# Gated DeltaNet mixer: the decay matrices of all four heads by two matmuls and two exps per chunk, instead of two matmuls and one exp per head

## The diff under test

Each chunk gets a second tile, LHg2, beside LHg. One matmul over 512 columns makes the matrices Dm of all four heads, another one those of Dt; each is followed by an exp over 512 elements, and each half of the result is multiplied by its mask. One multiply makes kt for all heads. All this is issued ahead of the first unit, and the per-head instructions for it are gone; the first yield of a unit stays. The new tiles lie in the upper half of hT, which nothing else uses at this point. All eight matrices are under one key, kEE.

```diff
--- before.py
+++ after.py
@@ -1140,6 +1140,10 @@
     LHg = big(k, 0)[:, 0:512].rearrange("p (h s) -> p h s", h=4)
     EE = big(k, 0)[:, 512:768].rearrange("p (a s) -> p a s", a=2)
     EE2 = big(k, 1)[:, 0:256].rearrange("p (a s) -> p a s", a=2)
+    hTf = k.hT[:, 4:8, :].bitcast(F32)
+    EEall = hTf[:, 0:2, :].rearrange("p a (h s) -> p (a h) s", s=128)
+    LHg2 = hTf[:, 2, :].rearrange("p (h s) -> p h s", h=4)
+    kEE, kL2 = ("gdn", "EEall"), ("gdn", "LHg2")
     KV = big(k, 1)[:, 512:1024]
     VBKB = bfv(k, 2)[:, 0:512].rearrange("p (a h x) -> p a h x", a=2, h=4)
     b14 = bfv(k, 14)
@@ -1204,27 +1208,39 @@
                     out=LHg, in0=mu.unsqueeze(1).to_broadcast([128, 4, 128]),
                     in1=c["gt"][:, ch, d * 4:(d + 1) * 4].unsqueeze(2).to_broadcast([128, 4, 128]), op=ALU.mult),
                     reads=["masks", "gdn_gt"], writes=[("gdn", "LHg")])
+                P.op("dve", lambda e, ch=ch, d=d, ml=ml: e.tensor_tensor(
+                    out=LHg2, in0=ml.unsqueeze(1).to_broadcast([128, 4, 128]),
+                    in1=c["gt"][:, ch, d * 4:(d + 1) * 4].unsqueeze(2).to_broadcast([128, 4, 128]), op=ALU.mult),
+                    reads=["masks", "gdn_gt"] + kHT, writes=[kL2])
+                psDm, pkDm = k.psn()
+                P.op("pe", lambda e, psDm=psDm, ml=ml: e.matmul(psDm[:, :], lhsT=ml, rhs=LHg.rearrange("p h s -> p (h s)"), start=True, stop=True),
+                     reads=["masks", ("gdn", "LHg")], writes=[pkDm])
+                P.op("act", lambda e, psDm=psDm: e.activation(out=EEall[:, 0:4, :], in_=psDm[:, :].rearrange("p (h s) -> p h s", h=4), func=AF.Exp),
+                     reads=[pkDm] + kHT, writes=[kEE])
+                psDt, pkDt = k.psn()
+                P.op("pe", lambda e, psDt=psDt, mu=mu: e.matmul(psDt[:, :], lhsT=mu, rhs=LHg2.rearrange("p h s -> p (h s)"), start=True, stop=True),
+                     reads=["masks", kL2], writes=[pkDt])
+                P.op("act", lambda e, psDt=psDt: e.activation(out=EEall[:, 4:8, :], in_=psDt[:, :].rearrange("p (h s) -> p h s", h=4), func=AF.Exp),
+                     reads=[pkDt], writes=[kEE])
+                for kind in range(2):
+                    P.op("dve", lambda e, kind=kind, d=d: e.tensor_tensor(
+                        out=EEall[:, kind * 4:(kind + 1) * 4, :], in0=EEall[:, kind * 4:(kind + 1) * 4, :],
+                        in1=M2[:, d, kind * 128:(kind + 1) * 128].unsqueeze(1).to_broadcast([128, 4, 128]), op=ALU.mult),
+                        reads=[kEE, "masks2"], writes=[kEE])
+                P.op("dve", lambda e, col=col: e.tensor_tensor(
+                    out=kt[:, :, :], in0=KV[:, 0:256].rearrange("p (h x) -> p h x", h=4),
+                    in1=EEall[:, 4:8, col:col + 1].to_broadcast([128, 4, 64]), op=ALU.mult),
+                    reads=[("gdn", "KV"), kEE], writes=[("gdn", "kt", hq) for hq in range(4)])
+
                 def unit(h, d=d, s=s, jj=jj, ch=ch, ts=ts, ml=ml, mu=mu, col=col):
                     b, pr = h % 2, h // 2
                     bs = slice(b * 64, (b + 1) * 64)
                     u = d * 4 + h
-                    ee = EE if h % 2 == 0 else EE2
-                    kee = ("gdn", "EE", h % 2)
+                    kee = kEE
                     at = attT[h]
                     kat = ("gdn", "att", h)
                     kn = big(k, S + 2 + pr)
                     qn = big(k, S + 0 + pr)
-                    psD, pkD = k.psn()
-                    P.op("pe", lambda e, psD=psD, h=h, ml=ml: e.matmul(psD[:, 0:128], lhsT=ml, rhs=LHg[:, h, :], start=True, stop=True),
-                         reads=["masks", ("gdn", "LHg")], writes=[pkD])
-                    P.op("pe", lambda e, psD=psD, h=h, ml=ml: e.matmul(psD[:, 128:256], lhsT=LHg[:, h, :], rhs=ml, start=True, stop=True),
-                         reads=["masks", ("gdn", "LHg")], writes=[pkD])
-                    P.op("act", lambda e, psD=psD, ee=ee: e.activation(out=ee, in_=psD[:, 0:256].rearrange("p (a s) -> p a s", a=2), func=AF.Exp),
-                         reads=[pkD], writes=[kee])
-                    P.op("dve", lambda e, ee=ee, d=d: e.tensor_tensor(out=ee, in0=ee, in1=M2[:, d, :].rearrange("p (a s) -> p a s", a=2), op=ALU.mult),
-                         reads=[kee, "masks2"], writes=[kee])
-                    P.op("dve", lambda e, h=h, ee=ee, col=col: e.tensor_scalar(out=kt[:, h, :], in0=KV[:, h * 64:(h + 1) * 64], scalar1=ee[:, 1, col:col + 1], scalar2=None, op0=ALU.mult),
-                         reads=[("gdn", "KV"), kee], writes=[("gdn", "kt", h)])
                     par = h % 2
                     AM, ATM = AMb[par], ATMb[par]
                     XR, XP = XRb[par], XPb2[par]
@@ -1236,14 +1252,14 @@
                     psK, pkK = k.psn()
                     P.op("pe", lambda e, psK=psK, kn=kn, bs=bs, ts=ts: e.matmul(psK[:, 0:128], lhsT=kn[bs, ts], rhs=kn[bs, ts], start=True, stop=True),
                          reads=[bigkey(S + 2 + pr)], writes=[pkK])
-                    P.op("dve", lambda e, psK=psK, ee=ee, Yb=Yb, ch=ch, u=u: e.scalar_tensor_tensor(
-                        out=Yb, in0=psK[:, 0:128], scalar=c["beta"][:, ch, u:u + 1], in1=ee[:, 0, :], op0=ALU.mult, op1=ALU.mult),
+                    P.op("dve", lambda e, psK=psK, Yb=Yb, ch=ch, u=u, h=h: e.scalar_tensor_tensor(
+                        out=Yb, in0=psK[:, 0:128], scalar=c["beta"][:, ch, u:u + 1], in1=EEall[:, h, :], op0=ALU.mult, op1=ALU.mult),
                         reads=[pkK, kee, "gdn_beta"], writes=[kY])
                     yield
                     psQ, pkQ = k.psn()
                     P.op("pe", lambda e, psQ=psQ, bs=bs, ts=ts, pr=pr: e.matmul(psQ[:, 0:128], lhsT=k.hT[bs, 2 + pr, ts], rhs=k.hT[bs, pr, ts], start=True, stop=True),
                          reads=kHT, writes=[pkQ])
-                    P.op("dve", lambda e, psQ=psQ, ee=ee, at=at: e.tensor_tensor(out=at, in0=psQ[:, 0:128], in1=ee[:, 1, :], op=ALU.mult),
+                    P.op("dve", lambda e, psQ=psQ, at=at, h=h: e.tensor_tensor(out=at, in0=psQ[:, 0:128], in1=EEall[:, 4 + h, :], op=ALU.mult),
                          reads=[pkQ, kee], writes=[kat])
                     first = (d == 0 and s == 0 and jj == 0 and h == 0 and l == 0 and g == 0)
                     if first:
```

## What the kernel has to compute

```python
gc = jnp.cumsum(g.reshape(bsz, H, nc, C), axis=-1)
diff = gc[..., :, None] - gc[..., None, :]
decay = jnp.where(incl, jnp.exp(jnp.where(incl, diff, 0.0)), 0.0)
a_mat = jnp.where(strict, jnp.einsum('bhncd,bhnsd->bhncs', kb, k) * decay, 0.0)
sol = lax.linalg.triangular_solve(a_mat + jnp.eye(C, dtype=a_mat.dtype), rhs, ...)
attn = jnp.where(incl, jnp.einsum('bhncd,bhnsd->bhncs', q, k) * decay, 0.0)
...
s = (s * jnp.exp(g_last)[..., None]
     + jnp.einsum('bhcd,bhce->bhde', k_i * jnp.exp(g_last - gc_i)[..., None], v_new))
```

## Where the time went without the edit

| what | value |
|---|---|
| time before, median of 2 runs | 7460.78 us (7458.34 to 7463.23) |
| profiled execution | 7444.73 us, span 7443.2 us |
| spans of the 8 cores | 7371.7 to 7443.2 us |
| PE busy | 4881.0 us (66%) |
| PEld busy | 3080.3 us (41%) |
| DVE busy | 3197.7 us (43%) |
| ACT busy | 2324.3 us (31%) |
| POOL busy | 244.0 us (3%) |
| mean granted TensorE clock, core 0 | 0.764 |

### One profiled run, no edit

How to read it: one execution, slowest core, us unless ns; L and a number is a source line. 1 busy time by engine, 2 the same in 40 slices (tenths; PEclk the granted TensorE clock), 3 DMA queues, 4 the chain that set the end, 5 groups by cost and what they waited for, 6 DMA issues and landing times.

```text
span 7443.2 us, 89154 instructions; the slowest of 8 cores (7371.7 to 7443.2 us)
## 1 busy us (share of the span) xinstructions
PE 4881.0 (66%) x22969; PEld 3080.3 (41%) x22969; DVE 3197.7 (43%) x8485; ACT 2324.3 (31%) x6144; POOL 244.0 (3%) x148
## 2 busy tenths in 40 slices
PE   3444377776974367777785446777687536777778
PEld 1113155554322245555343224555433223555533
DVE  3344444444225444444323444444423444444432
ACT  1122333333213233333322323333322323333322
POOL 1100000000000000000010000000010000000000
PEclk9966587777776577777897667777798857777789
DMA  5510000001321000000343100000043200000034
GB/s 173 174 43 12 26 2 2 2 2 40 106 84 35 15 13 2 2 2 1 96 133 118 32 24 1 1 18 1 1 123 98 72 12 13 1 18 1 1 82 122
DMA packets 459212, 316.96 MB, mean 43 GB/s; under 512 B 38204, under 2 KB 449694, under 8 KB 458720
## 3 DMA queue, kind: packets, MB, share of 16 engines
q1 hardware_dynamic: 458720, 311.26, 14.7%
HBM read 297.97 MB, written 13.12 MB: 42 GB/s over the span
## 4 chain that ended last, share of the span: by engine, by line
PE 50%; DVE 23%; ACT 12%; issue 11%; DMA 3%; DVEq 1%; ACTq 0%; SPq 0%; POOL 0%; POOLq 0%
PE pz_ps L1277 7%; PE pz_ps L1279 4%; PE pz_ps L704 4%; PE pz_ps L683 4%; PE pz_ps L687 4%; PE pz_ps L518 4%; DVE sb_BIG L558 3%; PE pz_ps L1303 3%; PE pz_ps L1313 2%; PE pz_ps L658 2%; DVE sb_BIG L1224 1%; DVE sb_BIG L1255 1%; PE pz_ps L1265 1%; PE pz_ps L1316 1%; DVEq L127 1%
## 5 line engine op out<-in xcount | busy, mean ns | idle before, releaser
L1277 PE MATMUL pz_ps<-sb_BIG 128*128 128x256 f32 x1536 | 617.9, 491 | 63.4 <-ACT sb_BIG L1270 46.7
L1288 DVE TENSOR_TENSOR sb_BIG<-sb_BIG,pz_ps 128x128 f32<-128x128 f32 x1024 | 294.3, 287 | 644.0 <-ACT sb_BIG L1281 575.9
L1279 PE MATMUL pz_ps<-sb_BIG 128*128 128x256 f32 x1536 | 549.0, 445 | 0.0
L296 POOL CAST sb_wb<-sb_stg 128x2048 bf16<-128x2048 f32 (+2 forms) x136 | 235.1, 1728 | 6860.4 <-DMA sb_stg<-w_out 2135.8
L518 PE MATMUL pz_ps<-sb_hT,sb_wb 128*128 128x512 bf16 x1536 | 376.9, 410 | 102.9 <-ACT sb_BIG L534 45.9
L1277 PEld LDWEIGHTS pz_ps<-sb_BIG 128*128 128x128 f32 x1536 | 323.1, 241 | 247.6 <-issue 202.0
L1279 PEld LDWEIGHTS pz_ps<-sb_BIG 128*128 128x128 f32 x1536 | 359.6, 234 | 71.7
L1290 DVE TENSOR_TENSOR sb_BIG<-sb_BIG,pz_ps 128x128 f32<-128x128 f32 x1024 | 294.3, 287 | 191.2 <-ACT sb_BIG L1282 118.0
L683 PE MATMUL pz_ps<-sb_hT,sb_wb 128*128 128x512 bf16 x1408 | 359.1, 401 | 19.6 <-ACT sb_hT L502 19.6
L687 PE MATMUL pz_ps<-sb_hT,sb_wb 128*128 128x512 bf16 x1408 | 352.9, 396 | 0.0
L692 DVE TENSOR_TENSOR sb_BIG<-sb_BIG,pz_ps 128x512 bf16<-128x512 f32 x176 | 121.1, 688 | 500.8 <-PE pz_ps L687 489.2
(11 more groups left out here) (309 smaller groups left out, 9085.8 us busy)
## 6 DMA issues: line engine op xcount, KB each, us to landing
sb_stg<-w_mod SPq DMA_DIRECT2D x48, 1024.0 KB, 7.1
sb_stg<-w_in SPq DMA_DIRECT2D x48, 1024.0 KB, 6.1
sb_stg<-w_gate SPq DMA_DIRECT2D x88, 512.0 KB, 4.0
sb_stg<-w_up SPq DMA_DIRECT2D x88, 512.0 KB, 5.3
sb_stg<-w_down SPq DMA_DIRECT2D x64, 704.0 KB, 4.7
sb_stg<-w_out SPq DMA_DIRECT2D x16, 1024.0 KB, 6.9
sb_BIG<-dftF SPq DMA_DIRECT2D x16, 512.0 KB, 3.8
sb_BIG<-dftI SPq DMA_DIRECT2D x16, 512.0 KB, 3.6
```

The source lines that it names most:

```text
L296: P.op(ceng, lambda e, b=b, s=s, nel=nel: e.tensor_copy(out=k.wb[b][:, 0:nel], in_=k.stg[s][:, 0:nel]), reads=rk, writes=[("wb", b)])
L1277: P.op("pe", lambda e, psA2=psA2, XR=XR, XP=XP, cur=cur: e.matmul(psA2[:, 0:256], lhsT=XR[cur][:, 0:128], rhs=XP[cur], start=True, stop=True),
L1279: P.op("pe", lambda e, psB2=psB2, XR=XR, XP=XP, cur=cur: e.matmul(psB2[:, 0:256], lhsT=XP[cur][:, 0:128], rhs=XR[cur], start=True, stop=True),
L1288: P.op("dve", lambda e, psA2=psA2, XP=XP, cur=cur, nxt=nxt: e.tensor_tensor(out=XP[nxt][:, 128:256], in0=XP[cur][:, 128:256], in1=psA2[:, ...
```

## A guess before measuring

A chain of short steps across TensorE, ScalarE and VectorE was taken to pace the 64 chunks. 2.6 us lost at the head, 1.6 saved in the middle: 7461 + 64 = 7525 us; predicted 7522, range 7445 to 7590.

## Measured

Slower: a run takes 1.2% more time than it did.

The changed kernel took 7545.92 us, the median of 11 runs (7539.44 to 7727.79), against 7494.34 us for ten runs of the kernel before (7426.04 to 7642.63). The ratio is 1.0117 with a 95% interval of 1.0071 to 1.0163: 1.2% slower, about 87 us, by the interval 53 to 121. Medians here are of all runs, but ratios are worked out from the fast runs alone, those in which neither die ran over 1% longer than the other at a lower clock, so a ratio is not the quotient of two medians.

The account below looks back on a forecast made before the run.

Parts of the forecast that it names:

- Direction and size of the whole: Whole kernel: 1.0 us lost per chunk, 64 us in all, 7522 us; chance 0.88 for within 2%.
- The start: Head of a chunk, LHg to first product with K: a longer chain, that product read 2.6 us later.
- One key for both halves: Head of a chunk: both mask multiplies, 0.69 us each, wait for the second exp, ending near 2752.1.
- The middle: Units 2 and 3 have their decay matrices ready; product with K at 2771.5, not 2773.18, 1.6 us saved.
- The back: Rest of a chunk after the middle: given no term; the clock was only said to move time either way.
- The rival, a shorter lull that keeps the clock up: Middle of a chunk: clock stays up through following matmuls, 1.0 us won per chunk on balance, 7397 us.
- A longer lull: Head of a chunk: TensorE's lull gets longer, so the clock may move the time; no size given.

## Review

### Why the prediction came out right, and where a step of it was mis-sized

Main cause of the measured outcome: the changed kernel puts the decay matrices of all four heads, in full-width steps that wait for each other, ahead of the first head's first product with K. That start of a chunk grew from 4.41 to 7.56 us, 3.15 us, while the middle of the chunk (up to the K product of heads 2 and 3) and its back (up to the next chunk) together gave back 0.77. The balance of 2.39 us over 64 chunks is 153 us in the trace.

Where the 3.15 us lie, in the mean of the 64 chunks on core 0:

| mean us | LHg to the first decay matmul | from there to the last exp | from there to the first K product |
|---|---|---|---|
| before | 0.93 | 2.14 | 1.33 |
| changed | 0.93 | 3.88 | 2.74 |
| steps moved, but narrow | 0.94 | 3.79 | 1.34 |
| wide for two heads, old places | 0.93 | 2.15 | 1.81 |
| changed, a key for each half | 0.94 | 3.81 | 1.93 |

More matmuls ahead of the first head cost 1.7 us, wide or narrow. The width costs 1.4 more, behind the last matmul: exp, multiplies and kt of all heads are left to do there, where narrow steps leave those of one head.

- **Direction and size of the whole.** Forecast were 7522 us and a loss of about 0.8%; measured were 7545.92 us and a ratio of 1.0117 (1.0071 to 1.0163). Direction and time came out, but the forecast loss of a chunk did not: 1.0 us was forecast, 2.39 measured. That the time still came within 24 us is luck. The forecast added its loss to 7461 us, the median of two runs, while seven of 19 later runs of the same kernel took 7380.8 to 7387.1 us; in the profiled execution of before (7444.73 us) the difference lay outside the chunks, as in one stretch of 973 us where six cores took 922 to 926. A base some 80 us high made up for a loss that was 89 us too small over 64 chunks. On the die that lost nothing between the stages the medians differ by 148 us, which is what the chunks say.

- **The start, forecast 2.6 us longer, was 3.15 longer.** The mechanism was as forecast: two matmuls of 512 columns at half clock, then the second exp, then both masks, then kt, then the product. The terms were too small. In one chunk the second exp began 3.91 us after the first matmul, where 3.45 was reckoned; and the two multiplies took 1.49 us, with 0.10 ahead of kt, where 1.38 was reckoned. The forecast's own terms add up to 2753.9 on its time axis, where it put 2754.1.

- **One key for both halves.** Forecast was that both multiplies wait for the second exp. The trace shows VectorE idle for 4.26 us until that exp. With a key for each half, and nothing else altered in what is computed or in its order, the start fell by 0.89 us and the period by 1.09, from 55.31 to 54.22 us. This bookkeeping makes up nearly half of the loss; the data need no such wait.

- **The middle, forecast 1.6 us shorter (1.7 by its own times), was 1.12 shorter.** In one chunk the product came 1.06 us behind ScalarE's copy, where 0.53 was reckoned from rows at full clock; 0.50 was granted there. The same move with the narrow steps of before shortened the middle by 1.52 us (21.78 to 20.26). The wide steps kept 0.4 of it from the changed kernel. In its middle TensorE was granted half clock for 7.41 us on core 0 (6.84 to 6.91 on cores 2 to 7), with the narrow steps for 5.07 (4.76 to 4.95 there).

- **The back, forecast unchanged, was 0.35 us longer.** Its instructions are the same, and its time at half clock went from 11.83 to 14.28 us. The forecast had only named the clock as something that may move the time either way, and put no sum on it. The place of the loss fits the clock. In 24 of the 60 chunks on core 0 (those with the fewest VectorE instructions in the back) the first 7.2 us behind the K product of heads 2 and 3 take the same time in both kernels, and the changed one is 0.76 us behind 5 us later; there the clock rises later, with 0.57 granted in the tenth us against 0.94. In 22 others, with four more VectorE instructions there, a later rise cost under 0.1 us. With narrow steps the back took 26.85 us against 26.73. So the 0.35 us of the back go with the clock, and at most about 0.4 of the middle; no run changed the clock alone.

- **The rival, a shorter lull that keeps the clock up and makes the kernel faster, didn't come about.** Heads 2 and 3 did find their matrices ready, but the back was granted less of the clock and not more: TensorE also lost the four matmuls that had stood in the middle. That this missing work brings the clock down earlier is open. The kernels that moved the work have the most half clock in the back (14.28, 13.62 with narrow steps, 14.17 with two keys), those with the steps of before the least (11.83, and 11.88 with VectorE held up), but wide steps for two heads at the old places, where nothing left the middle, have 12.78. No run put other work in its place.

- **A longer lull is not shown to be the reason either.** With VectorE held up for 3.78 us ahead of the first product and TensorE's work untouched, middle and back stayed within 0.12 us of before. That lull lay wholly at half clock, while the changed kernel's lies mostly at full clock, so what is ruled out is a longer lull at half clock. Most of a chunk's loss is the wait at its start.

Batching and place taken apart: the move alone, with narrow steps, cost 0.24 us a chunk (52.92 to 53.16; ratio 1.0023, interval 0.9956 to 1.0091, no measurable difference). Wide steps for two heads at the old places cost 0.69 (53.61; ratio 1.007, 1.0021 to 1.012). Both together, four heads wide and ahead of all, cost 2.39: more than the sum, since the width of four heads, joined by one key, then lies ahead of the first product.

The Trainium skill, in "VectorE: DVE Perf Modes", section "The TRN2 errata — SBUF-src ops pay a fixed extra latency per instruction", says that small operations pay a fixed cost each and that tiles of 512 elements or more spread it out. The trace agrees on busy time: a mask multiply took 0.43 us for 256 elements and 0.69 for 512. But VectorE was idle for more than half of the time before and after, so that saving bought nothing. The mask and kt multiplies fell from 175.9 to 115.8 us in all on core 0, and 43.8 of the difference went into the second LHg tile.

The Trainium skill, in "TensorE: Matmul & The Clock Gate", section "Part 1: The HAM clock gate (the "warmup" mystery)", says that half rate is the state at rest and that activity lifts it. The trace agrees: in the kernel before, 0.50 was granted over the start of each chunk, and in one of them 0.57 over the 8 us behind it and 1.00 over the next 13.64. In the changed kernel the lift often came too late to be of use: over 60 chunks the clock in the last 2 us ahead of the first product was 0.91 on average (0.50 before), in a lull of TensorE, and in the 8 us behind it was 0.57 (0.58 before).

### What to carry to other kernels

Before small steps are merged, look at which of them is on the chain: in a chunk whose engines wait for each other, one wide step delays its first consumer by its full width, and narrow steps that overlap are faster although they are more instructions. Work moved ahead of the first consumer must be weighed at the start against what it frees later, at the clock that each place is granted. Where a tile is written in halves, give each half a key of its own (0.9 us of a 7.6 us start here). And where the slowest core loses time in stretches that a change doesn't touch, measure the period of what it does touch: here the whole time showed 87 us and the chunks 153.

### What the runs showed that was not expected

- TensorE's granted clock rose near the end of its burst of matmuls at the chunk's start, stayed up while the engine was idle, and was gone again when the next matmuls came. In one chunk it was 0.57 and 1.00 in the last two us with matmuls, 1.00 in 2.00 us with 0.00 us busy, then 0.57 over the next 8 us.
- A lull 3.78 us longer, at half clock, left the clock of what followed as it was (0.61 against 0.57 in the 8 us behind it, in one chunk of each kernel; 0.59 against 0.58 over the chunks of core 0).
- Five multiplies of 128x512 into the same tile took 3.87 us and began 0.80 us apart, because each waited for the last. The two multiplies that make LHg and LHg2, of the same width but into two tiles and with no wait between them, began 0.60 us apart (2755.32 and 2755.92).
